# Head norms of a forgetting-attention mixer: four tile sums into four column groups, and fans of signed high and low rows in fp32r

### What does this kernel compute?

```python
def rmsnorm(x, g):
    xf = x.astype(jnp.float32)
    y = xf * lax.rsqrt(jnp.mean(xf * xf, axis=-1, keepdims=True) + EPS)
    return (y * g.astype(jnp.float32)).astype(x.dtype)

def even_mixer(h, w_in, b_f, conv_w, conv_b, conv_norm, q_norm, k_norm, w_out):
    z = h @ w_in
    u, g, q, k, v, f_logit = jnp.split(z, splits, axis=-1)
    a = u * jax.nn.sigmoid(g)
    a = causal_depthwise_conv(a, conv_w) + conv_b          # 31 taps
    a = jax.nn.silu(rmsnorm(a, conv_norm))
    q = rmsnorm(q.reshape(b, s_len, N_HEADS_B, HEAD_DIM), q_norm)
    k = rmsnorm(k.reshape(b, s_len, N_HEADS_B, HEAD_DIM), k_norm)
    ...
    o = forgetting_attention(q, k, v, log_f)
    return jnp.concatenate([a, o.astype(a.dtype)], axis=-1) @ w_out
```

### What does the change do?

A tile's head sums now go to its own four rows of the bank: four tiles write to partitions 0, 32, 64 and 96 on, with one shared 4-column selector, and the four matmuls stand one behind the other, after the fifth unit of "qk" and after the second block of the first unit of "v". The inverse roots are computed on all 128 partitions. ScalarE then copies them to fp32r (high), and VectorE writes, with a per-row factor, the low part into the rows whose factor is 1 and the negated high part into the others, so that a 4-row fp32r fan with entries -1 and 1 (`fan_rows`, made by GpSimd) gives their sum. The second root stands ahead of convolution taps on ScalarE and VectorE, and taps are moved from the last step of "qk" to "v".

```diff
-    head_sel = own("head_sel", [P, QK, 2 * HEADS])
+    TILE_ROWS = 4
+    head_sel = own("head_sel", [P, TILE_ROWS])
+    fan_rows, low_rows = own("fan_rows", [P, P], f32r), own("low_rows", [P, 1])
...
-    TAPS_V, TAPS_T = [2, 2, 2], 1
-    ACT_TAPS_A, ACT_TAPS_QK, ACT_TAPS_V = [3, 3, 4, 3], [0, 4, 4, 4, 4, 4, 5, 5], [2, 3, 2, 3, 3, 2]
+    TAPS_V, TAPS_T = [1, 2, 3], 1
+    ACT_TAPS_A, ACT_TAPS_QK, ACT_TAPS_V = [3, 3, 4, 3], [0, 4, 4, 4, 4, 4, 5, 2], [4, 4, 4, 2, 2, 2]
...
-    V_FANS = [(0, 2), (1, 0), (2, 0), (2, 2), (3, 0), (3, 1)]
+    V_SUMS, V_FANS = (0, 1), [(0, 2), (1, 0), (2, 1), (2, 2), (3, 0), (3, 1)]
...
+                    pool.memset(raws(fan_rows[:, :]), 0.0).then_inc(fan_ready, 1)
+                    for n in range(P // 32):
+                        for row, fill in ((0, -1.0), (2, 1.0)):
+                            pool.wait_ge(fan_ready, 2 * n + row // 2 + 1)
+                            pool.affine_select(out=fan_rows[:, :], in_=raws(fan_rows[:, :]), compare_op=ALU.not_equal,
+                                               fill=fill, base=-(32 * n + row), pattern=[[-1, 2], [0, HD]],
+                                               channel_multiplier=1).then_inc(fan_ready, 1)
...
+            def head_hi(n):
+                act.wait_ge(head_full, n)
+                act.activation(head_rows[n - 1][:, :], bank[4 + n][:, :], ACT.Copy).then_inc(head_high, 1)
...
                     qk_high(0)
                     qk_high(1)
+                    head_root(2)
+                    split_hi(ph, 0, 2)
+                    qk_high(2)
+                    head_hi(2)
                     conv_taps(ACT_TAPS_V[0])
-                    head_root(2)
-                    qk_high(2)
-                    split_hi(ph, 0, 2)
+                    qk_high(3)
                     conv_taps(ACT_TAPS_V[1])
-                    qk_high(3)
+                    split_hi(ph, 0, 3)
                     conv_taps(ACT_TAPS_V[2])
-                    split_hi(ph, 0, 3)
...
+            def head_lo(n):
+                dve.wait_ge(low_ready, 1)
+                dve.wait_ge(head_high, n)
+                dve.scalar_tensor_tensor(head_rows[n - 1][:, :], bank[4 + n][:, :], low_rows[:, 0:1],
+                                         raws(head_rows[n - 1][:, :]), ALU.mult, ALU.subtract).then_inc(qk_rstd, 1)
...
-                pe.matmul(bank[4 + n % 2][:, :], head_fan[n // AB][:, n % AB, :], head_rstd[n // AB][:, :],
-                          start=True, stop=True).then_inc(qk_fanned, 1)
+                rows = slice(n % AB * 32, n % AB * 32 + TILE_ROWS)
+                pe.matmul(bank[4 + n % 2][:, :], fan_rows[rows, :], head_rows[n // AB][rows, :], start=True, stop=True)\
+                    .then_inc(qk_fanned, 1)
...
-                pe.matmul(bank[6][0:2 * HEADS, :], head_sel[:, HEAD_ORDER[n], :], qk_sq_at[n % 4],
-                          start=n % AB == 0, stop=n % AB == AB - 1).then_inc(qk_sum, 1)
+                for n in range(n0, n0 + AB):
+                    pe.wait_ge(qk_sq, n + 1)
+                    rows = slice((n - n0) * 32, (n - n0) * 32 + TILE_ROWS)
+                    pe.matmul(bank[6][rows, :], head_sel[:, :], qk_sq_at[n % 4], start=True, stop=True)\
+                        .then_inc(qk_sum, 1)
...
-                        if i >= 2:
-                            head_sum(i - 2)
+                        if i == AB:
+                            head_sums(0)
...
-                            if (u, tb) in ((0, 0), (0, 1)):
-                                head_sum(QK - 2 + tb)
+                            if (u, tb) == V_SUMS:
+                                head_sums(AB)
```

More of the change, by code:

```diff
@@ L196, in trunk @@
     NORM_AT = H + (AB + 2) * ROW
[L197 to L202, removed]
+    h_rough = at("h_rough", [P, S], f32, NORM_AT)
+    h_mean, h_log = (at(name, [P, S], f32, H + (2 * AB + 2 + n) * ROW) for n, name in enumerate(("h_mean", "h_log")))
+    head_rows = [at(f"head_rows{n}", [P, S], f32r, H + (4 * AB - 2 + n) * ROW) for n in range(2)]
     qk_nrm = at("qk_nrm", [P, 2, S], f32, ACTED)
@@ L327, in trunk @@
         qk_out, qk_sq, qk_sum = sem("qk_out"), sem("qk_sq"), sem("qk_sum")
-        head_rough = sem("head_rough")
+        head_rough, head_full, head_high = sem("head_rough"), sem("head_full"), sem("head_high")
+        low_ready = sem("low_ready")
         qk_mean, qk_root, qk_rstd, qk_fanned = sem("qk_mean"), sem("qk_root"), sem("qk_rstd"), sem("qk_fanned")
@@ L458, in _ @@
                                pattern=[[-1, P]], channel_multiplier=1).then_inc(consts_ready, 1)
-            pool.memset(head_sel[:, :, :], 0.0).then_inc(sel_ready, 1)
+            pool.memset(head_sel[:, :], 0.0).then_inc(sel_ready, 1)
             pool.wait_ge(sel_ready, 1)
[L462 to L468, removed]
+            for half in range(2):
+                pool.memset(head_sel[half * HD:(half + 1) * HD, half::2], 1.0).then_inc(sel_ready, 1)
+            pool.wait_ge(sel_ready, 3)
             pool.memset(raws(mask_r[:, :]), 0.0).then_inc(mask_cleared, 1)
@@ L662, in head_root @@
                 act.wait_ge(head_rough, n)
-                act.activation(bank[4 + n][0:2 * HEADS, :], h_rough[:, :], ACT.Square).then_inc(qk_root, 1)
+                act.activation(bank[4 + n][:, :], h_rough[:, :], ACT.Square).then_inc(qk_root, 1)
+            def head_hi(n):
+                act.wait_ge(head_full, n)
+                act.activation(head_rows[n - 1][:, :], bank[4 + n][:, :], ACT.Copy).then_inc(head_high, 1)
             def pair(ph):
@@ L874, in _ @@
                     for i in range(ph.units):
+                        if i == AB + 2:
+                            head_hi(1)
                         split_hi(ph, i // 4, i % 4 + 2)
@@ L1119, in qk_low @@
                                          raws(hi[:, t % AB, :]), ALU.mult, ALU.subtract).then_inc(qklo_ready, 1)
-            heads = slice(0, 2 * HEADS)
             def head_mean(n):
                 dve.wait_ge(qk_sum, AB * n)
-                dve.tensor_scalar(h_mean[:, :], bank[6][heads, :], 1.0 / HD, EPS, ALU.mult, ALU.add)\
-                    .then_inc(qk_mean, 1)
+                dve.tensor_scalar(h_mean[:, :], bank[6][:, :], 1.0 / HD, EPS, ALU.mult, ALU.add).then_inc(qk_mean, 1)
             def head_invert(n):
-                square = bank[4 + n][heads, :]
+                root = bank[4 + n][:, :]
                 dve.wait_ge(qk_root, n)
-                link(dve.scalar_tensor_tensor(square, square, -0.5, h_mean[:, :], ALU.mult, ALU.mult))
-                dve.scalar_tensor_tensor(head_rstd[n - 1][:, :], square, 1.5, h_rough[:, :], ALU.add, ALU.mult)\
-                    .then_inc(qk_rstd, 1)
+                link(dve.scalar_tensor_tensor(root, root, -0.5, h_mean[:, :], ALU.mult, ALU.mult))
+                dve.scalar_tensor_tensor(root, root, 1.5, h_rough[:, :], ALU.add, ALU.mult).then_inc(head_full, 1)
+            def head_lo(n):
[3 more added lines that the diff above has]
+                                         raws(head_rows[n - 1][:, :]), ALU.mult, ALU.subtract).then_inc(qk_rstd, 1)
             def conv_norm(t):
@@ L1152, in attention @@
                 qk_scale(1)
+                head_mean(2)
                 qk_low(0)
-                head_mean(2)
                 qk_scale(2)
                 qk_low(1)
+                qk_scale(3)
                 conv_taps(TAPS_V[0])
                 split_lo(ph, 0, 2)
-                qk_scale(3)
+                head_invert(2)
                 qk_low(2)
-                head_invert(2)
+                head_lo(2)
                 qk_low(3)
+                split_lo(ph, 0, 3)
                 conv_taps(TAPS_V[1])
-                split_lo(ph, 0, 3)
                 qk_scale(4)
@@ L1256, in _ @@
                         dve.tensor_tensor(qk_raw[:, i, :], bank[i % 4][:, :], rstd[:, :], ALU.mult).then_inc(qk_out, 1)
+                        split_lo(ph, i // 4, i % 4 + 2)
                         if i == AB + 2:
-                            head_invert(1)
-                        split_lo(ph, i // 4, i % 4 + 2)
+                            head_lo(1)
                         if i == 0:
@@ L1273, in _ @@
                                 .then_inc(cum_ready, 1)
+                        if i == AB:
+                            dve.wait_ge(fan_ready, 9)
+                            dve.tensor_tensor(low_rows[:, :], raws(fan_rows[:, 0:1]), raws(fan_rows[:, HD:HD + 1]),
+                                              ALU.max).then_inc(low_ready, 1)
                         if i == AB + 1:
@@ L1281, in _ @@
                         conv_taps(TAPS_QK[i])
+                        if i == AB + 1:
+                            head_invert(1)
                 elif ph.kind == "v":
@@ L1531, in fan @@
                 if n == 0:
-                    pe.wait_ge(fan_ready, 6)
+                    pe.wait_ge(fan_ready, 9)
                     pe.wait_ge(col_ready, 1)
@@ L1537, in fan, with head_sums @@
```

(18 more changed lines are left out.)

### What does the profiler show before the change?

How to read it: one execution, slowest core, us unless ns; L and a number is a source line. 1 busy time by engine, 2 the same in 40 slices (tenths; PEclk the granted TensorE clock), 3 DMA queues, 4 the chain that set the end, 5 groups by cost and what they waited for, 6 DMA issues and landing times.

```text
span 1887.3 us, 22491 instructions
## 1 busy us (share of the span) xinstructions
PE 1865.3 (99%) x8333; PEld 1523.6 (81%) x8333; DVE 841.8 (45%) x969; ACT 656.8 (35%) x851; POOL 365.9 (19%) x317
## 2 busy tenths in 40 slices
PE   8999999999989999999999999999999999999999
PEld 6888888887568888888888888888888888888887
DVE  5433433377776534333434344333455444344321
ACT  5333332246866433332224333322312343333221
POOL 3111111139883211110111111101113121111000
PEclk9999999999999999999999999999999999999999
DMA  5333343332102333333323333433233333333331
GB/s 158 92 98 100 93 119 92 86 82 76 33 7 85 100 100 92 97 108 108 92 82 89 100 100 89 121 93 99 78 96 94 101 91 99 100 91 106 109 113 38
DMA packets 341404, 174.86 MB, mean 93 GB/s; under 512 B 6304, under 2 KB 340332, under 8 KB 341356
## 3 DMA queue, kind: packets, MB, share of 16 engines
q1 hardware_dynamic: 337100, 172.12, 31.6%
q10 hardware_dynamic: 4256, 2.11, 0.4%
HBM read 172.10 MB, written 2.10 MB: 92 GB/s over the span
## 4 chain that ended last, share of the span: by engine, by line
PE 91%; POOL 3%; DVE 2%; ACT 2%; issue 1%; DMA 0%; SPq 0%; ACTq 0%; POOLq 0%
PE bank L1290 30%; PE bank L1291 30%; PE bank L1292 30%; POOL conv L499 2%; DVE w_lo L950 1%; POOL probs_a L594 0%; ACT w_hi L637 0%; DVE conv L986 0%; DMA x_rows<-in_x 0%; PE bank L1353 0%; DVE pt_lo L1189 0%; PE bank L1538 0%; PE bank L1488 0%; ACT tap_prod L770 0%; DVE neg_max L1196 0%
## 5 line engine op out<-in xcount | busy, mean ns | idle before, releaser
L950 DVE TENSOR_TENSOR w_lo<-raw,w_hi 128x1024 fp32r<-128x1024 f32 (+2 forms) x308 | 407.1, 1323 | 734.9 <-ACT w_hi L637 734.5
L1290 PE MATMUL bank<-xg_hi,w_hi 128*128 128x512 f32 x1728 | 677.0, 392 | 3.3 <-DVE w_lo L950 2.7
L1292 PE MATMUL bank<-xg_hi,w_lo 128*128 128x512 f32 x1728 | 672.9, 389 | 0.0
L1291 PE MATMUL bank<-xg_lo,w_hi 128*128 128x512 f32 x1728 | 672.8, 389 | 0.0
L637 ACT ACTIVATE w_hi<-raw 128x1024 fp32r<-128x1024 f32 (+2 forms) x308 | 340.1, 1104 | 767.6 <-PE bank L1292 767.4
L1290 PEld LDWEIGHTS bank<-xg_hi,w_hi 128*128 128x128 f32 x1728 | 324.6, 188 | 78.0 <-issue 5.2
L1291 PEld LDWEIGHTS bank<-xg_lo,w_hi 128*128 128x128 f32 x1728 | 324.7, 188 | 68.4 <-issue 1.4
L1292 PEld LDWEIGHTS bank<-xg_hi,w_lo 128*128 128x128 f32 x1728 | 324.6, 188 | 67.3
L516 POOL TENSOR_TENSOR scaled<-acted,rstd 128x512 f32<-128x512 f32 x92 | 118.8, 1291 | 860.8 <-ACT acted L688 849.3
L1290 PE MATMUL bank<-h_hi,w_hi 128*128 128x512 f32 x704 | 274.4, 390 | 0.0
L1292 PE MATMUL bank<-h_hi,w_lo 128*128 128x512 f32 x704 | 274.0, 389 | 0.0
(11 more groups left out here) (192 smaller groups left out, 1127.9 us busy)
## 6 DMA issues: line engine op xcount, KB each, us to landing
raw<-in_ffn_w_gate SPq DMA_DIRECT2D x88, 512.0 KB, 3.8
raw<-in_ffn_w_up SPq DMA_DIRECT2D x88, 512.0 KB, 3.8
raw<-in_ffn_w_down SPq DMA_DIRECT2D x64, 704.0 KB, 4.5
raw<-in_od_w_in SPq DMA_DIRECT2D x24, 512.0 KB, 3.8
raw<-in_ev_w_in SPq DMA_DIRECT2D x20, 512.0 KB, 3.8
raw<-in_ev_w_out SPq DMA_DIRECT2D x16, 256.0 KB, 2.8
raw<-in_od_w_out SPq DMA_DIRECT2D x8, 512.0 KB, 3.8
x_rows<-in_x SPq DMA_DIRECT2D x4, 512.0 KB, 6.8
```

The source lines that it names most:

```text
L950: dve.tensor_tensor(w_lo[:, u % 2, c0:c0 + n], raw[:, u % 4, 0:n], raws(w_hi[:, u % 2, c0:c0 + n]), ALU.subtract).then_inc(wlo_ready, 1)
L1290: pe.matmul(dst, a[0], b[0], start=start, stop=False)
L1291: pe.matmul(dst, a[0], b[1], start=False, stop=False)
L1292: return pe.matmul(dst, a[1], b[0], start=False, stop=stop)
```

### What were the times without the change?

| what | value |
|---|---|
| median of 3 runs | 1890.64 us (1890.52 to 1890.94) |
| profiled execution, its time | 1889.06 us |
| profiled execution, its span | 1887.3 us |
| TensorE busy, share of the span | 1865.3 us, 99% |
| VectorE busy | 841.8 us, 45% |
| ScalarE busy | 656.8 us, 35% |
| GpSimd busy | 365.9 us, 19% |
| TensorE's share of the chain that ended last | 91% |

### What happened to the run time?

New time over old: 1.0023, so close to no change.

The kernel takes 1894.16 us (median of 14 runs) against 1890.91 us for the kernel before: a ratio of 1.0023, 95% interval 1.0016 to 1.003. The change made it slower, by 3.25 us (3.0 to 5.7 by the interval). The profiled execution took 1895.62 us, its span is 1893.8 us.

A forecast was written before the change was run, and what follows sets the result against it. The prediction took TensorE to bound the kernel through "qk" and "v". Savings of 5 us (fans), 5.8 (sums) and 2 (second root), less 4 of waits, gave about 9 us: 1882 us, range 1876 to 1888.

The forecast's parts named there:

- The sizes of the matmuls: In "qk" and "v": eight fp32r fans save about 5 us, two sets of sums in column groups 5.8 us (65 to 35).
- the first sentence of the forecast: Through "qk" and "v" TensorE bounds the kernel, busy for all 38 us of the first stretch and 35.67 of the second.
- the 4 us of waits: In "qk" and "v": 4 us taken back, as earlier TensorE meets weight splits and squares behind taps, with added VectorE and ScalarE passes.
- The term for the second root: In "v": the second root ahead of taps may remove a 2.33 us wait for low weights, counted as 2 us saved.
- The strongest rival: In "v": late weights and half clock are the loss; splitting them earlier wins 5 to 7 us; no chance given.
- The way to the other side: Column groups run one after another, TensorE waits in each "v" unit, half clock behind: about 1892 us; groups running together 65 to 35.

### Why was the prediction wrong?

The forecast was 1882 us, faster by 9; the kernel takes 1894.16 us, slower by 3 (ratio 1.0023, interval 1.0016 to 1.003).

**The sizes of the matmuls were right.** The forecast gave 5 us for eight fans in fp32r and 5.8 us for two sets of sums in column groups. Four sums that write to four column groups take 0.97 us, one took 0.96: 8 x 0.96 - 2 x 0.97 = 5.7 us. A fan at full clock takes 0.42 us where it took 1.05, and the first two together 0.72 where they took 1.91: 6 x 0.63 + 1.19 = 5.0 us. The Trainium skill, page "TensorEngine Tiling (Array Packing)", section "Theoretical Speedup", gives up to 4 times for a dimension of at most 32; this trace agrees for the sums, four in 0.97 us.

**The step that failed is the first sentence of the forecast: that TensorE bounds the kernel in "qk" and "v" because it is busy for 38.00 and 35.67 of 38 us.** A busy engine need not be the one that paces. The chain of waits of the kernel before, taken for this stretch alone, says so. Its first line for 440 to 482 us ("qk"), cut at its end:

```profile
by line: POOL conv L499 47.8%; issue 21.5%; ACT tap_prod L770 6.0%; ACT w_hi L637 4.8%; DVE w_lo L950 4.6%; ACT L657 3.1%; POOL row_add L574 2.3%; ACT conv L764 1.7%; ACT h_rough L657 1.5%; ACT h_log L655 1.5%; DVE h_mean L1126 1.4%; ACT qk
```

No matmul is in this stretch of the chain: GpSimd's adds and ScalarE's products lead to the end, and TensorE keeps pace beside them. In "v" the chain of the kernel before does go over the matmuls, but with little room. ScalarE makes the last high part of k there behind its last tap product, and this is how long it waited for a fan's result (timeline of ScalarE, kernel before):

```profile
514.29 0.71 ACT L770 ACTIVATE tap_prod<-a_in,conv_w 128x486 f32<-128x486 f32 x1 [0.28 <-POOL conv L499]
515.33 0.73 ACT L779 ACTIVATE k_hi<-qk_nrm,qk_gain 128x512 fp32r<-128x512 f32 x1 [0.33 <-DVE qk_nrm L1110]
```

A TensorE that is earlier by more than 0.33 us meets a ScalarE that is still at its products, and these wait for GpSimd. A run shows how little there was to gain: with six sums and six fans of the kernel before cut to 64 columns, and nothing else changed, 8.6 us of TensorE's work were gone and the time fell by 3.0 us. In its profiled execution, 2.5 us shorter than that of the kernel before, the last high part of k came only 0.24 us earlier, behind a product that waited for GpSimd; the rest came with a shorter step of VectorE and a higher clock in attention, both without a known cause. TensorE has 91% of the chain over the whole span and none of it in "qk". The Trainium skill, page "Perfetto Trace Analysis", section "Optimization Strategy", says that the most-contended engine can change over time in a kernel with several regimes; this trace agrees, as GpSimd's adds have 47.8% of the chain in "qk".

**The term that was mis-sized is the 4 us of waits.** TensorE's waits from 440 to 600 us grew from 8.0 to 18.3 us, by 10.3, about all of the 10.7 us saved; on top of that TensorE ran at 0.81 of its clock in "v", where it had run at 0.96, and at 0.82 from 516 to 560 us, where it had run at 0.92. The granted clock fell to its lower level, 1.2 GHz, behind the waits of 4.40 us (first fan) and 4.70 us (last unit of "v"): 512-column matmuls then start every 0.43 us instead of 0.23. With the old order of taps and steps and the new matmuls the waits were 18.0 us as well, and the time that of the kernel before.

**The term for the second root had the wrong sign.** The forecast took 2 us for a wait of 2.33 us for low weights that the earlier root (the inverse root for the last four tiles) might remove. That wait, for the third unit of "v", did go; but a wait of 4.70 us came at the fourth unit, since the split of its weights stands behind eight tap products that ScalarE only began at 500.17, when the second root was through, and two of which waited for GpSimd to free a buffer (0.54 and 0.67 us).

**A term was missing.** The forecast had no price for what the earlier root and the moved products do to GpSimd; putting the order back was worth 3.9 us.

**Main cause of the slowdown: the new order starves GpSimd.** Three of ScalarE's tap products were moved from the last step of "qk" into "v", and the second root, with two table loads of 1.28 us, was put ahead of the first products of "v". ScalarE then idled 3.03 us where the three products had been, worked through the root, idled 2.02 us more for VectorE's part of it, and GpSimd had no product for 9.73 us. Timeline of ScalarE, the two waits:

```profile
490.20 0.72 ACT L776 ACTIVATE q_hi<-qk_nrm,qk_gain 128x512 fp32r<-128x512 f32 x1 [3.03 <-DVE qk_nrm L1110]
499.67 0.60 ACT L660 ACTIVATE head_rows<-bank 128x512 fp32r<-128x512 f32 x1 [2.02 <-DVE bank L1131]
```

GpSimd's 25 adds ended at 526.93 instead of 519.93, and the second scores of attention (its second group of products of q and k) came 0.4 us behind, at 527.36 instead of 520.33. The two profiled executions are 6.6 us apart and the medians 3.25, so these 7 us are more than the loss of a usual execution. The chain of the kernel after from there on:

```profile
499.67 0.60 ACT head_rows L660
500.27 0.61 ACT tap_prod L767
500.88 0.07 issue
500.95 1.27 POOL conv L496
...
520.03 1.53 POOL conv L496
521.58 0.03 ACT tap_prod L767
521.61 0.58 issue
522.19 0.72 ACT k_hi L776
522.91 0.03 issue
522.93 1.74 DVE k_lo L1118
524.67 2.63 DVE v_lo L1181 x4
```

It runs over GpSimd's adds for 20 us, then over ScalarE's last product, which waited for a buffer, and through the high and low parts of k and v. With the whole order put back, and all of the new matmuls kept, the kernel took 1890.24 us, the time of before (ratio 1.0002, 0.9993 to 1.0011), and the long gap was gone. With the three products alone moved back it took 1890.76 us and the gap fell to 5.41 us. With the second root alone moved behind four products it took 1892.36 us. Both parts cost, the products more; they overlap, as their gains of 3.4 and 1.8 us are more than the 3.9 of the whole order, which also holds VectorE's list.

**The strongest rival fell.** If TensorE's late weights in "v" and the lower clock behind them had been the loss, splitting those weights ahead of the taps had to win 5 to 7 us. Moved there, they took the wait of 4.70 us away, the clock stayed at 1.00 from 500 to 515 us, and the time was 1894.49 us: TensorE waited 6.46 and 4.06 us at the start of attention instead. A smaller cost is the making of the fan's rows on GpSimd between its adds, 5.15 us instead of 3.38: made early, the kernel took 1892.91 us, 1.25 us less.

**The way to the other side was half seen.** The forecast's slower case, about 1892 us, needed the column groups to run one after the other. They ran at once, and waits for weights with a lower clock behind them came all the same. That its 1892 us lie near the measured time is luck: its column groups were wrong, and moving the late weights ahead did not change the time.

**What stays open.** The first fan's wait of 4.40 us, for rows whose low part VectorE makes behind a weight split that itself waits for ScalarE, stood in every variant of the kernel after that ran; taking it away was not tried. Nor was a lighter tap chain with the new matmuls and the old order, so it isn't shown what the saved 10.7 us would be worth once GpSimd and ScalarE have room, or how much of them the added steps (the copy of the high rows, the low rows, the fan's rows) take back.

### What carries over to other kernels?

Before a faster matmul is priced, take the chain of waits for the stretch it stands in, not for the whole span, and look for the engine whose work ends just ahead of the next stage: here a TensorE earlier by 0.33 us at the end of "v" already met the taps' chain, and 10.7 us saved on a busy TensorE, with the steps added for it, came to nothing even with the old order. In a list of steps that feeds another engine through a few buffers, a long step must not be put ahead of the feeding, and the products ahead of it must be enough to last: three products moved cost 3.4 us. A wait that a reordering removes at TensorE is no gain until the start of the next stage is seen to move.

### What did the runs show of the hardware that was not expected?

Four fp32 matmuls with 4 columns of weights each, written to partitions 0, 32, 64 and 96 of one bank, ran at the same time: their first passes start at 487.90 and 487.91, their second at 488.33 and 488.34, and all four took 0.97 us. GpSimd's selections over 128 x 128 elements did not all take the same time: five of the eight that make the fan's rows took 0.29 to 0.30 us, as one did at the program's start, and the other three 1.34, 0.54 and 0.58. Why is not shown. With the gaps between them, as each waits for the one before, the eight took 4.93 us from the first start to the last end, where the four of 16 x 256 that they replaced took 2.40.
